# Entry of a diffusion layer: modulation made in columns, its sums shared with VectorE, loads in another order

## The chip, the core and the metric

One core of a Trainium2 chip runs one launch of the kernel. The metric is the device time of that launch in microseconds (us); for the kernel before it is 2418.41, the median of three runs between 2416.87 and 2420.29. TensorE has two clock levels, 1.2 and 2.4 GHz; the profile states the granted clock as a share of the higher one.

## What is computed

A layer of a diffusion backbone works on 2048 latent tokens and 256 context tokens of 1024 channels. Ahead of everything the tokens are normed, scaled and shifted by vectors made from `c` (latent) or `c_ctx` (context), and multiplied by the input weights. In a short form of the reference:

```python
mod = silu(c) @ w_mod + b_mod              # the same with c_ctx; w_mod is 1024 x 6144
shift, scale = mod[0:1024], mod[1024:2048] # the first two of six parts
h = rmsnorm(x, norm_pre_mix) * (1 + scale) + shift
q, k, v, g, z, xbc, dt_f, dt_b = split(h @ w_in)   # context: no q, g, z
# then retention and state-space scans, output projection, mixture of experts
```

## The kernel before

`program` runs six stages one after another; `front` is the first. It makes the modulated tokens and the projections. The tokens are 18 tiles of 128, taken in pairs: nine pairs, which the code counts by `t` (below: tile 0, tile 1). Tile 0 is the context; its two halves are `j` = 0 and 1. All products of the projection are made in three parts, high weights by high tokens, low weights by high tokens, high weights by low tokens, from operands split into a high part (ScalarE copies into the fp32r type) and a low part (VectorE subtracts).

**Entry.** Four chunks of `w_mod`, 1024 x 512 each (2 MB), hold the columns for shift and scale. Before, TensorE multiplies them with `c` and `c_ctx`, each spread over 64 columns of the stationary operand, in 4 x 8 x 2 passes of 512 columns (L817), VectorE copies the rows of results out of PSUM (L933), TensorE turns them into columns, one 128-block at a time with two columns of the identity (L825), and VectorE adds bias, one and gain (L952 to L956). Then ScalarE modulates the turned tokens of tile 0 (`modulate`, L627 and L634) and VectorE makes the low part (`low_h`, L892).

**First weights.** The weights of k, v and q come in twelve pieces of 512 KB, two k-blocks each, into a ring of four slots `w_first`. `load_first(n)` on SP waits until the low part of piece n - 4 is made; `high_first` (L659) is ScalarE's copy, `low_first` (L929) VectorE's subtraction. A product of k needs four low parts, of v eight, of q twelve.

**Order on the engines.** Each engine and the SP queue take their list in order; waits are semaphores written out by hand. TensorE: modulation, the turn of tile 0's first half within it (`turn_x`, L772), the turn of its second half once the first is modulated, then the products of tile 0 (k, k, turn of tile 1's first half, v, v, turn of its second half, dt), then tile 1 and so on. A tile's products wait for its low parts. ScalarE: squares of the rows, conversions, modulation of each half, remaining conversions, the weights of dt (`high(0)`), the squares of tile 1. VectorE: norms, copies, low parts, in the same sense. The turn of tile 1's first half waits for its norm on VectorE, which waits for two small steps on GpSimd after ScalarE's square. SP issues w_mod, tile 0's rows, vectors of bias and gain as columns of four-byte elements, the twelve pieces, dt's weights, and then the rope tables and tile 1's rows (`load_x(1)`), whose second half waits for the turn of tile 0's second half.

## Time and profile before

| | us |
|---|---|
| median of the runs | 2418.41 |
| the profiled execution, its own time | 2429.87 |
| its span | 2428.2 |
| TensorE busy | 2212.7 (91%) |
| VectorE busy | 1399.6 (58%) |
| ScalarE busy | 1055.8 (43%) |
| GpSimd busy | 644.0 (27%) |
| mean granted clock of TensorE | 0.958 |

Rows of the timeline are in microseconds from the span's start; a row with x8 merges eight instructions of one line, and its duration runs from the first's start to the last's end. PE is TensorE's matmul, PEld its weight load, DVE is VectorE, ACT ScalarE, SPq the queue of issues on SyncE. Matmuls overlap at their ends, so a merged row divided by its count gives the distance between starts. A bracket tells how long the engine had been idle and what ended it.

### The profile page before, as it was taken

Reading aid. Unit: us, or ns where it says so; the run is one execution under the profiler, and the core shown is the slowest. Engines: PE = TensorE matmul, PEld = TensorE weight load, DVE = VectorE, ACT = ScalarE, POOL = GpSimd, SP = SyncE. Lnnn points to the kernel's source line nnn. Section 1 sums busy time; section 2 is a strip of 40 time slices with the busy share of each in tenths; the row PEclk is TensorE's granted clock in tenths of the full one; section 3 lists DMA queues with packets and bytes.
Section 4 is the critical chain, followed back from the end, with each engine's and each line's share of the span. In section 5 each row is a group of like instructions: output and inputs, shape, how many; then the busy total and the mean of one; then the engine's idle time right before and its main releaser. Section 6 shows DMA issues by size and latency. Waiting matters only on the chain. (4 is left out here: it accounts for less than half of the span.)

```text
span 2428.2 us, 35328 instructions
## 1 busy us (share of the span) xinstructions
PE 2212.7 (91%) x11572; PEld 1838.4 (76%) x11573; DVE 1399.6 (58%) x2063; ACT 1055.8 (43%) x1517; POOL 644.0 (27%) x646
## 2 busy tenths in 40 slices
PE   7999999999997779997999839999999999999990
PEld 4788888899997668886888727777777777777770
DVE  3422222376555668886577745855666664647776
ACT  3432222243223036664222225745666664546763
POOL 0000000000000658886122232322333233223213
PEclk9999999999998989998999859999999999999995
DMA  8532333655553976664553255987988887758997
GB/s 283 192 153 96 131 127 145 179 167 191 172 175 101 351 285 228 224 222 156 189 192 140 96 148 154 351 261 218 310 257 257 275 255 226 232 164 256 348 350 289
DMA packets 302556, 518.78 MB, mean 214 GB/s; under 512 B 38486, under 2 KB 211062, under 8 KB 297704
## 3 DMA queue, kind: packets, MB, share of 16 engines
q1 hardware_dynamic: 276040, 439.52, 53.7%
q0 software_dynamic: 17216, 44.60, 8.5%
q10 hardware_dynamic: 9216, 33.56, 3.4%
q8 instruction: 51, 0.84, 0.1%
q14 instruction: 33, 0.27, 0.0%
HBM read 397.28 MB, written 129.09 MB: 217 GB/s over the span
## 5 line engine op out<-in xcount | busy, mean ns | idle before, releaser
L2386 DVE TENSOR_TENSOR e_w_low<-e_w_whole,e_w_high 128x2048 fp32r<-128x2048 f32 x192 | 431.3, 2288 | 93.1 <-ACT e_w_high L2338 93.1
L2338 ACT ACTIVATE e_w_high<-e_w_whole 128x2048 fp32r<-128x2048 f32 x192 | 356.4, 1907 | 24.0 <-PEq L1681 12.2
L2292 PE MATMUL e_pG<-e_w_high,e_xT 128*128 128x512 f32 x768 | 306.2, 399 | 1.2 <-ACT e_xT L2331 1.2
L2293 PE MATMUL e_pG<-e_w_low,e_xT 128*128 128x512 f32 x768 | 306.0, 398 | 0.0
L810 PE MATMUL proj_acc<-w_high,hT_high 128*128 128x512 f32 x672 | 264.2, 393 | 3.8 <-DVE hT_low L892 3.8
L810 PE MATMUL proj_acc<-w_low,hT_high 128*128 128x512 f32 x672 | 262.7, 391 | 0.0
L810 PE MATMUL proj_acc<-w_high,hT_low 128*128 128x512 f32 x672 | 262.4, 391 | 0.0
L2311 PE MATMUL e_pY<-e_w_high,e_hT 128*128 128x512 f32 x768 | 225.8, 406 | 0.0
L2296 PE MATMUL e_pG<-e_w_high,e_xT 128*128 128x512 f32 x768 | 195.5, 396 | 0.0
L1076 DVE SCALAR_TENSOR_TENSOR conv_out<-ch,cw,conv_out 128x258 f32<-128x258 f32 x288 | 120.5, 483 | 95.1 <-ACT conv_out L721 94.9
L2292 PEld LDWEIGHTS e_pG<-e_w_high,e_xT 128*128 128x128 f32 x768 | 145.7, 190 | 37.2 <-issue 1.6
L2311 PEld LDWEIGHTS e_pY<-e_w_high,e_hT 128*128 128x128 f32 x768 | 142.5, 190 | 41.1 <-issue 9.6
L2293 PEld LDWEIGHTS e_pG<-e_w_low,e_xT 128*128 128x128 f32 x768 | 145.7, 190 | 35.6
L2296 PEld LDWEIGHTS e_pG<-e_w_high,e_xT 128*128 128x128 f32 x768 | 144.6, 188 | 35.2
L800 PE MATMUL proj_acc<-hT_high,w_high 128*128 128x256 f32 x576 | 164.3, 285 | 0.0
L800 PE MATMUL proj_acc<-hT_low,w_high 128*128 128x256 f32 x576 | 163.6, 284 | 0.0
L800 PE MATMUL proj_acc<-hT_high,w_low 128*128 128x256 f32 x576 | 163.6, 284 | 0.0
L810 PEld LDWEIGHTS proj_acc<-w_high,hT_high 128*128 128x128 f32 x672 | 126.8, 189 | 30.1 <-DVE hT_low L892 4.5
L810 PEld LDWEIGHTS proj_acc<-w_high,hT_low 128*128 128x128 f32 x672 | 126.7, 189 | 26.7
L810 PEld LDWEIGHTS proj_acc<-w_low,hT_high 128*128 128x128 f32 x672 | 126.9, 189 | 25.3
L1889 PE MATMUL r_py<-r_w_high,r_yT 128*128 128x512 f32 x512 | 145.2, 400 | 0.0
L2395 DVE SCALAR_TENSOR_TENSOR e_hid<-e_sg,e_rows_held,e_pG 128x256 f32<-128x256 f32 x96 | 45.8, 477 | 165.0 <-ACT e_sg L2343 161.4
(290 smaller groups left out, 4160.8 us busy)
## 6 DMA issues: line engine op xcount, KB each, us to landing
e_w_whole<-in_moe_w_gate_dram SPq DMA_DIRECT2D x64, 1024.0 KB, 8.0
e_w_whole<-in_moe_w_up_dram SPq DMA_DIRECT2D x64, 1024.0 KB, 10.5
e_w_whole<-in_moe_w_down_dram SPq DMA_DIRECT2D x64, 1024.0 KB, 8.8
by_token<-tok SPq DMA_DIRECT2D x32, 512.0 KB, 3.6
w_in_raw<-in_w_mod_dram SPq DMA_DIRECT2D x32, 512.0 KB, 3.9
m_tok<-by_token SPq DMA_DIRECT2D x16, 768.0 KB, 5.4
s_kv<-by_token SPq DMA_DIRECT2D x20, 512.0 KB, 6.6
modulated_high<-hT_high SPq DMA_DIRECT2D x9, 1024.0 KB, 3.9
```

The costliest lines, as they stand in the source:

```text
L800: m = nc.tensor.matmul(bank[:, b * 2 * P:(b + 1) * 2 * P], a[:, PLACE[c], k, w], h[:, s, k], start=(k == 0 and n == 0), stop=(k == KD - 1 ...
L810: m = nc.tensor.matmul(bank, h[:, s, k, span], (wh if high_ else wl)[:, PLACE[c], k], start=(k == 0 and n == 0), stop=(k == KD - 1 and n = ...
L1076: V.scalar_tensor_tensor(out=v[:, c], in0=chb[:, c, k:k + OUT], scalar=cw[:, k, c:c + 1], in1=v[:, c], op0=ALU.mult, op1=ALU.add).then_inc ...
L1889: m = nc.tensor.matmul(py[:, s, n], yT[:, s, part, k], with_[:, k, n * 512:(n + 1) * 512], start=(k == 0 and part == 0 and with_ is wh), s ...
L2292: nc.tensor.matmul(pG[:, half], xT[:, 0, k], wh[:, half, w], start=(k == 0), stop=False)
L2293: nc.tensor.matmul(pG[:, half], xT[:, 0, k], wl[:, half, w], start=False, stop=False)
L2296: m = nc.tensor.matmul(pG[:, half], xT[:, 1, k], wh[:, half, k * 512:(k + 1) * 512], start=False, stop=(k == KD - 1))
L2311: m = nc.tensor.matmul(pY[:, n], hT[:, part, k], with_[:, 2, c0:c0 + 512], start=(k == 0 and part == 0 and with_ is wh), stop=(k == DE // ...
L2338: nc.scalar.activation(wh[:, third, part], raw[:, third, part], ACT.Copy).then_inc(whs.sem, 1)
L2386: nc.vector.tensor_tensor(wl[:, third, part], raw[:, third, part], wh[:, third, part].bitcast(F32), ALU.subtract).then_inc(wls.sem, 1)
L2395: nc.vector.scalar_tensor_tensor(out=hid[:, half * 256:(half + 1) * 256], in0=sg[:, half], scalar=held[:, 1, 2:3].bitcast(F32), in1=pG[:, ...
```

## The change

The four chunks are loaded in halves, in the order shift 0, scale 0, shift 1, scale 1. A block of 128 columns of `w_mod` is now the stationary operand and the two vectors are a moving operand of two columns (`mod_products`), so that results come out as columns. Two blocks are summed by turns, each in its own PSUM bank, and the two halves of k go to sums of their own, added by VectorE. Of chunks 1 and 2 (in the order of loading) VectorE sums the last two blocks itself, k by k, 256 columns for each of the two vectors (`row_sums`); TensorE then sums over the partitions with a column of ones (`sum_rows`). The bias, the gain, `c` and `c_ctx` are loaded as rows and turned by TensorE (`turn_rows`). Columns are finished in two halves (`columns`), and the first half of tile 0 is modulated, split and made low in halves of 512 columns, around the first four conversions of `w_first`. The second half of tile 0 follows after conversions 4 and 5. SP issues the identity and the vectors first, and tile 1's rows and the rope tables behind the eighth piece instead of behind the twelfth and dt's weights.

```diff
-    NMOD = 4
+    MODS = (0, 2, 1, 3)
+    BY_DVE = (1, 2)
+    SUMS = (2, 4)
...
-        ccol = kit.sb("ccol", [P, 2, KD], stack=st)
-        ncol = kit.sb("ncol", [P, KD], stack=st)
-        bcol = kit.sb("bcol", [P, 2, KD], stack=st)
+        crow = kit.sb("c_rows", [64, P], stack=st)
+        bncol = kit.sb("mod_columns", [P, 3, KD], stack=st)
...
-        wm = [kit.at(f"w_mod{t}", [P, KD, 512], at) for t, at in enumerate((g["w_high_at"], g["w_low_at"], hh_at, hl_at))]
-        shift_scale = kit.at("shift_scale", [P, NMOD * 512], g["w_high_at"])
+        wm = [kit.at(f"w_mod{i}", [P, KD, 512], at) for i, at in enumerate((hh_at, hl_at, g["w_low_at"], g["w_high_at"]))]
         w_first = kit.at("w_first", [P, RING, 2, 512], under)
-        both = kit.at("c_both", [P, KD, P], rope_at)
+        place = kit.places(rope_at)
+        msums = place("mod_sums", [P, 2, 2, 2 * P])
+        ones = place("ones", [P, 1])
...
+        def sums_of(i, half, b, n, c=0, every=False):
+
+            bank = acc[:, SUMS[i // 2] + b % 2, 0:16].rearrange("p (a h q c) -> p a h q c", a=2, h=2, q=2)[:, i % 2, half]
+            return bank if every else bank[:, b // 2, c:c + n]
...
-            for n, src in enumerate((io["c"].rearrange("a d -> (a d)"), io["c_ctx"])):
-                sp.dma_start(ccol[:, n, :], src.rearrange("(k p) -> p k", p=P), allow_slow_non_contiguous=True).then_inc(c_in.sem(0), 16)
             msrc = io["w_mod"].rearrange("o (k p) (n f) -> n p (o k) f", p=P, f=512)
-            sp.dma_start(wm[0][:], msrc[0]).then_inc(wm_in.sem(0), 16)
+
+            def load_mod(i):
+                for half in range(2):
+                    ks = slice(half * 4, half * 4 + 4)
+                    sp.dma_start(wm[i][:, ks], msrc[MODS[i]][:, ks]).then_inc(wm_in.sem(2 * i + half), 16)
+
             sp.dma_start(g["ident"][:, :], io["ident"]).then_inc(ident_in.sem(0), 16)
+            sp.dma_start(crow[0:KD], io["c"].rearrange("a (k p) -> (a k) p", p=P)).then_inc(c_in.sem(0), 16)
+            sp.dma_start(crow[KD:2 * KD], io["c_ctx"].rearrange("(k p) -> k p", p=P)).then_inc(c_in.sem(0), 16)
+            load_mod(0)
+            sp.dma_start(crow[32:32 + 2 * KD], io["b_mod"][:, 0:2 * D].rearrange("o (k p) -> (o k) p", p=P)).then_inc(cols_in.sem(0), 16)
+            sp.dma_start(crow[32 + 2 * KD:32 + 3 * KD], io["norm_pre_mix"].rearrange("o (k p) -> (o k) p", p=P)).then_inc(cols_in.sem(0), 16)
             load_x(0)
-            for t in range(1, NMOD):
-                sp.dma_start(wm[t][:], msrc[t]).then_inc(wm_in.sem(t), 16)
-            sp.dma_start(ncol[:, :], io["norm_pre_mix"].rearrange("o (k p) -> p (o k)", p=P), allow_slow_non_contiguous=True).then_inc(cols_in.sem(0), 16)
-            sp.dma_start(bcol[:].rearrange("p a k -> p (a k)"), io["b_mod"][:, 0:2 * D].rearrange("o (k p) -> p (o k)", p=P), allow_slow_non_contiguous=True).then_inc(cols_in.sem(0), 16)
-            for n in range(len(FIRST)):
+            for i in range(1, len(MODS)):
+                load_mod(i)
+            for n in range(6):
+                load_first(n)
+            sp.wait_ge(summed.sem, summed.at(1))
+            load_rope(0)
+            for n in (6, 7):
+                load_first(n)
+            load_x(1)
+            for n in range(8, len(FIRST)):
                 load_first(n)
             load_w(0)
-            sp.wait_ge(row_acc.sem, row_acc.at(NMOD - 1))
-            load_rope(0)
-            load_x(1)
             load_w(1)
             load_w(2)
...
+            nc.gpsimd.memset(ones[:], 1.0).then_inc(ones_set.sem, 1)
...
-            act.wait_ge(c_in.sem(0), c_in.at(0))
-            nc.scalar.activation(g["csil"][:], ccol[:], ACT.Silu).then_inc(csilu.sem, 1)
+            def modulate_half(half):
+                act.wait_ge(cols.sem, cols.at(half))
+                for k in range(4 * half, 4 * half + 4):
+                    m = nc.scalar.activation(hraw[:, k], xT[:, k], ACT.Identity,
+                                             bias=g["cols"][:, 0, k, 1:2], scale=g["cols"][:, 1, k, 1:2])
+                if half:
+                    m.then_inc(hTm.sem, 1)
+                    act.wait_ge(hTm.sem, hTm.at(0, 1))
+                else:
+                    m.then_inc(hm0.sem, 1)
+                    act.wait_ge(hm0.sem, hm0.at(0))
+                ks = slice(4 * half, 4 * half + 4)
+                nc.scalar.activation(hh[:, 0, ks, 0:P], hraw[:, ks], ACT.Copy).then_inc((hTh if half else hh0).sem, 1)
+
+            act.wait_ge(c_turned.sem, c_turned.at(0, 1))
+            nc.scalar.activation(g["csil"][:].rearrange("p a k -> p (a k)"), acc[:, 0, 0:2 * KD], ACT.Silu).then_inc(csilu.sem, 1)
             for j in range(2):
                 square(0, j)
-            for n in range(6):
+            act.wait_ge(xTd.sem, xTd.at(0, 1))
+            act.wait_ge(ssq.sem, ssq.at(0))
+            modulate_half(0)
+            for n in range(4):
                 high_first(n)
-            act.wait_ge(cols.sem, cols.at(0))
-            modulate(0, 0)
+            modulate_half(1)
+            for n in (4, 5):
+                high_first(n)
+            modulate(0, 1)
             for n in (6, 7):
                 high_first(n)
-            modulate(0, 1)
...
-            pe.wait_ge(spread.sem, spread.at(0))
-            for t in range(NMOD):
-                pe.wait_ge(wm_in.sem(t), wm_in.at(0))
-                for k in range(KD):
-                    m = nc.tensor.matmul(acc[:, t], both[:, k], wm[t][:, k], start=(k == 0), stop=(k == KD - 1))
-                m.then_inc(row_acc.sem, 1)
-                if t == 1:
-                    pe.wait_ge(ident_in.sem(0), ident_in.at(0))
-                    turn_x(0, 0)
-            for t in range(NMOD):
-                pe.wait_ge(row.sem, row.at(t))
-                for b in range(4 * t, 4 * t + 4):
-                    m = nc.tensor.matmul(acc[:, NMOD, 2 * b:2 * b + 2], shift_scale[:, b * P:(b + 1) * P], g["ident"][:, 0:65:64], start=True, stop=True)
-            m.then_inc(turned_mod.sem, 1)
+            def turn_rows(bank, lo, hi):
+                nc.tensor.transpose(acc[:, bank, 0:hi - lo], crow[lo:hi, :], g["ident"][lo:hi, lo:hi]).then_inc(c_turned.sem, 1)
+
+            def mod_products(i, blocks):
+                for half in range(2):
+                    pe.wait_ge(wm_in.sem(2 * i + half), wm_in.at(0))
+                    for two_blocks in blocks:
+                        for k in range(4 * half, 4 * half + 4):
+                            for b in two_blocks:
+                                m = nc.tensor.matmul(sums_of(i, half, b, 2), wm[i][:, k, b * P:(b + 1) * P], g["csil"][:, :, k], start=(k % 4 == 0), stop=(k % 4 == 3))
+                return m
+
+            def sum_rows(n):
+                pe.wait_ge(by_rows.sem, by_rows.at(n))
+                for c in range(2):
+                    for b in (2, 3):
+                        m = nc.tensor.matmul(sums_of(BY_DVE[n], 0, b, 1, c), msums[:, n, c, (b - 2) * P:(b - 1) * P], ones[:], start=True, stop=True)
+                return m
+
+            pe.wait_ge(ident_in.sem(0), ident_in.at(0))
+            pe.wait_ge(c_in.sem(0), c_in.at(0))
+            turn_rows(0, 0, 2 * KD)
+            pe.wait_ge(csilu.sem, csilu.at(0))
+            mod_products(0, ((0, 1), (2, 3)))
+            pe.wait_ge(cols_in.sem(0), cols_in.at(0))
+            turn_rows(1, 32, 32 + 3 * KD)
+            mod_products(1, ((0, 1),))
+            turn_x(0, 0)
+            pe.wait_ge(ones_set.sem, ones_set.at(0))
+            sum_rows(0).then_inc(summed.sem, 1)
+            mod_products(2, ((0, 1),))
+            mod_products(3, ((0, 1), (2, 3)))
+            sum_rows(1).then_inc(summed.sem, 1)
             turn_x(0, 1)
...
-            def leave_row(t):
-                dve.wait_ge(row_acc.sem, row_acc.at(t))
-                V.tensor_copy(shift_scale[:, t * 512:(t + 1) * 512], acc[:, t]).then_inc(row.sem, 1)
+            def row_sums(n):
+
+                i = BY_DVE[n]
+                for k in range(KD):
+                    if k % 4 == 0:
+                        dve.wait_ge(wm_in.sem(2 * i + k // 4), wm_in.at(0))
+                    for c in range(2):
+                        part, scale, to = wm[i][:, k, 2 * P:4 * P], g["csil"][:, c, k:k + 1], msums[:, n, c]
+                        if k == 0:
+                            V.tensor_scalar(to, part, scale, None, ALU.mult).then_inc(by_rows.sem, 1)
+                        else:
+                            dve.wait_ge(by_rows.sem, by_rows.at(n, 2 * (k - 1) + c + 1))
+                            V.scalar_tensor_tensor(out=to, in0=part, scalar=scale, in1=to, op0=ALU.mult, op1=ALU.add).then_inc(by_rows.sem, 1)
+
+            def columns(half):
+                dve.wait_ge(summed.sem, summed.at(half))
+                for b in range(2):
+                    for a in range(2):
+                        V.tensor_tensor(columns_of(half, a, b), sums_of(2 * half + a, 0, b, 2, every=True), bncol[:, a, 4 * half + b:4 * half + 4:2, None].to_broadcast([P, 2, 2]), ALU.add).then_inc(cols.sem, 1)
+                for b in range(2):
+                    for a in range(2):
+                        dve.wait_ge(cols.sem, cols.at(half, 2 * b + a + 1))
+                        n = 1 if 2 * half + a in BY_DVE else 2
+                        to = columns_of(half, a, b)[:, 0:n]
+                        V.tensor_tensor(to, sums_of(2 * half + a, 1, b, 2, every=True)[:, 0:n], to, ALU.add).then_inc(cols.sem, 1)
+                ks = slice(4 * half, 4 * half + 4)
+                to = g["cols"][:, 1, ks]
+                dve.wait_ge(cols.sem, cols.at(half, 8))
+                V.scalar_tensor_tensor(out=to, in0=to, scalar=1.0, in1=bncol[:, 2, ks, None].to_broadcast([P, 4, 2]), op0=ALU.add, op1=ALU.mult).then_inc(cols.sem, 1)
+
+            def columns_of(half, a, b):
+                return g["cols"][:, a, 4 * half + b:4 * half + 4:2]
+
+            def low_half(half):
+                if half:
+                    dve.wait_ge(hTh.sem, hTh.at(0, 1))
+                else:
+                    dve.wait_ge(hh0.sem, hh0.at(0))
+                ks = slice(4 * half, 4 * half + 4)
+                m = V.tensor_tensor(hl[:, 0, ks, 0:P], hraw[:, ks], hh[:, 0, ks, 0:P].bitcast(F32), ALU.subtract)
+                if half:
+                    m.then_inc(hTl.sem, 1)
 
             dve.wait_ge(csilu.sem, csilu.at(0))
-            for n in range(2):
-                V.tensor_copy(both[:, :, n * 64:(n + 1) * 64], g["csil"][:, n, :, None].to_broadcast([P, KD, 64])).then_inc(spread.sem, 1)
             for j in range(2):
                 norm(0, j)
-            leave_row(0)
-            leave_row(1)
+            row_sums(0)
+            dve.wait_ge(c_turned.sem, c_turned.at(0, 2))
+            V.tensor_copy(bncol[:].rearrange("p a k -> p (a k)"), acc[:, 1, 0:3 * KD]).then_inc(bn.sem, 1)
+            dve.wait_ge(bn.sem, bn.at(0))
+            row_sums(1)
+            columns(0)
+            low_half(0)
             for n in range(4):
                 low_first(n)
-            leave_row(2)
-            low_first(4)
-            leave_row(3)
-            low_first(5)
-            turned_cols = acc[:, NMOD, 0:32].rearrange("p (a k c) -> p a k c", a=2, c=2)
-            dve.wait_ge(cols_in.sem(0), cols_in.at(0))
-            dve.wait_ge(turned_mod.sem, turned_mod.at(0))
-            for n in range(2):
-                V.tensor_tensor(g["cols"][:, n], turned_cols[:, n], bcol[:, n, :, None].to_broadcast([P, KD, 2]), ALU.add).then_inc(cols.sem, 1)
-            dve.wait_ge(cols.sem, 2)
-            V.tensor_scalar(g["cols"][:, 1], g["cols"][:, 1], 1.0, None, ALU.add).then_inc(cols.sem, 1)
-            dve.wait_ge(cols.sem, 3)
-            V.tensor_tensor(g["cols"][:, 1], g["cols"][:, 1], ncol[:, :, None].to_broadcast([P, KD, 2]), ALU.mult).then_inc(cols.sem, 1)
-            low_h(0, 0)
+            columns(1)
+            low_half(1)
+            for n in (4, 5):
+                low_first(n)
+            low_h(0, 1)
             for n in (6, 7):
                 low_first(n)
-            low_h(0, 1)
```

## Rows read from the trace of the kernel before

**Rows 1.** The page: its head, and TensorE's busy tenths in 40 equal slices.

```profile
span 2428.2 us, 35328 instructions
...
PE   7999999999997779997999839999999999999990
```

**Rows 2.** TensorE's waits, first 300 us: us in total, times, longest.

```profile
PE proj_acc L810 <- DVE hT_low L892: 3.8, 2, 3.5
PE xT L772 <- DVE xt L885: 1.4, 1, 1.4
```

**Rows 3.** Timeline of TensorE in the entry: start, us, engine, line, operation.

```profile
10.71 16.29 PE L817 MATMUL proj_acc<-w_mod,c_both 128*128 128x512 f32 x32 [10.71 <-DMA w_mod<-in_w_mod_dram]
11.69 0.34 PEld L817 LDWEIGHTS proj_acc<-w_mod,c_both 128*128 128x128 f32 x1 [0.52 <-issue]
48.94 1.94 PE L772 MATMUL xT<-ident,xt 128*128 128x128 f32 x8 [3.87 <-ACT hT_whole L627]
51.20 0.80 PE L810 MATMUL proj_acc<-w_high,hT_high 128*128 128x512 f32 x1 [0.32 <-DVE hT_low L892]
64.57 1.10 PE L772 MATMUL xT<-ident,xt 128*128 128x128 f32 x8 [1.40 <-DVE xt L885]
```

**Rows 4.** Stretches: us; busy of PE, PEld, DVE, ACT, POOL; PEclk, DMA share, GB/s.

```profile
10.70:26.80 16.10, 16.09 (x32) 7.04 (x33) 2.20 (x3) 2.30 (x4) 1.91 (x5) 1.00 1.05 389
45.20:51.20 6.00, 1.95 (x9) 1.58 (x9) 1.88 (x6) 5.27 (x11) 0.00 (x0) 0.57 0.36 110
```

**Rows 5.** Timeline of VectorE and ScalarE in the entry.

```profile
15.63 0.75 DVE L885 TENSOR_SCALAR xt<-xt,stat 128x1024 f32<-128x1024 f32 x1 [0.72 <-POOL stat L209]
45.18 0.26 DVE L952 TENSOR_TENSOR cols<-proj_acc,bcol 128x16 f32<-128x16 f32 x2 [0.87 <-PE proj_acc L825]
45.90 2.90 ACT L627 ACTIVATE hT_whole<-xT,cols 128x128 f32<-128x128 f32 x8 [2.84 <-DVE cols L956]
51.06 2.35 DVE L929 TENSOR_TENSOR w_low<-w_first,w_high 128x1024 fp32r<-128x1024 f32 x2
55.56 3.89 ACT L659 ACTIVATE w_high<-w_first 128x1024 fp32r<-128x1024 f32 x4
61.68 1.06 ACT L615 ACTIVATE hT_whole<-xt 128x1024 f32<-128x1024 f32 x1 [2.03 <-DMA xt<-in_x_dram]
```

**Rows 6.** Timeline of SP's issues in the entry.

```profile
0.92 0.46 SPq L470 DMA_DIRECT2D ccol<-in_c_dram  x1
1.43 0.57 SPq L470 DMA_DIRECT2D ccol<-in_c_ctx_dram  x1
2.06 0.57 SPq L472 DMA_DIRECT2D w_mod<-in_w_mod_dram  x1
2.67 0.97 SPq L473 DMA_DIRECT2D ident<-in_ident_dram  x1
26.15 27.66 SPq L467 DMA_DIRECT2D w_first<-in_w_in_dram  x12
55.80 0.90 SPq L406 DMA_DIRECT2D xt<-in_x_dram  x2
```

**Rows 7.** A later stage: 16 chained sums on TensorE, and its stretch's clock.

```profile
1388.16 3.47 PE L1907 MATMUL r_pl<-r_wr,r_hT 128*128 128x36 f32 x16
1380.70:1400.00 19.30, 10.72 (x48) 10.36 (x48) 15.19 (x70) 3.14 (x9) 4.60 (x6) 0.50 0.14 56
```

**Rows 8.** VectorE's convolution taps: eight of them, and the group (busy, mean ns).

```profile
507.34 3.27 DVE L1076 SCALAR_TENSOR_TENSOR conv_out<-ch,cw,conv_out 128x258 f32<-128x258 f32 x8
L1076 DVE SCALAR_TENSOR_TENSOR conv_out<-ch,cw,conv_out 128x258 f32<-128x258 f32 x288 | 120.5, 483 | 95.1 <-ACT conv_out L721 94.9
```

**Rows 9.** Timeline: operations on 512 columns, ScalarE and VectorE.

```profile
71.18 0.60 ACT L653 ACTIVATE tok<-proj_acc 128x512 f32<-128x512 f32 x1 [1.48 <-PE proj_acc L810]
67.27 0.69 DVE L924 TENSOR_TENSOR tok<-tok,rope_sine_part 128x512 f32<-128x512 f32 x1
```

**Rows 10.** A stretch early in tile 1, columns as in the stretches above.

```profile
83.60:87.00 3.40, 3.40 (x10) 2.64 (x9) 1.48 (x2) 0.04 (x1) 0.00 (x0) 0.51 1.03 419
```

More of the change, by code:

```diff
@@ L316, in front @@
         cols_in = kit.landing("mod_columns_in", dmas=2)
-        wm_in = kit.landing("w_mod_in", NMOD)
+        wm_in = kit.landing("w_mod_in", 2 * len(MODS))
         first_in = kit.landing("w_first_in", RING)
@@ L321, in front @@
         csilu = kit.counter("c_silu")
-        spread = kit.counter("c_spread", 2)
-        row_acc = kit.counter("mod_row_acc")
-        row = kit.counter("mod_row")
-        turned_mod = kit.counter("mod_columns_turned")
-        cols = kit.counter("mod_columns_ready", 4)
+        c_turned = kit.counter("c_rows_turned", 2)
+        bn = kit.counter("mod_columns_copied")
+        ones_set = kit.counter("ones_set")
+        by_rows = kit.counter("mod_sums", 2 * KD)
+        summed = kit.counter("mod_columns_summed")
+        cols = kit.counter("mod_columns_ready", 9)
+        hm0 = kit.counter("hT_first_half_modulated")
+        hh0 = kit.counter("hT_first_half_high")
         consts = kit.counter("constants_set", 4)
@@ L784, in free @@
                 elif p == 0 and t == 0:
-                    pe.wait_ge(cols.sem, cols.at(0))
+                    pe.wait_ge(cols.sem, cols.at(1))
             def products(p, s, o):
```

## The prediction

> **What bounds the kernel now.** I read the page first. TensorE is busy in 91% of the span and nearly every one of the 40 slices after the first shows 9 [rows 1], so the kernel is a queue of TensorE work, and a microsecond taken from the stretch before that queue starts comes off the end unless a wait or a lower clock takes it back. The chain of waits on the page starts from the last instruction and covers only the last stage, so it says nothing of the entry. Next come TensorE's own waits in the first 300 us: beside the entry there are only two kinds, 1.4 us for the rows of tile 1 (turned between the k and the v products of tile 0) and two waits for a tile's low half, the longer of 3.5 us ahead of tile 1 [rows 2]. Then the entry itself: the first product starts at 51.20 [rows 3]. Up to 45 us TensorE works without a break on the modulation [rows 3, 4]; from 45.18 to 51.20 the columns, the modulation of one half and its split follow one another on VectorE and ScalarE while TensorE's granted clock falls to 0.57 on the average [rows 4, 5]. After the change the limits are, in order, the load of w_mod at 389 GB/s [rows 4], VectorE, and then the chain that converts w_first and makes tile 1 ready. The last decides.
>
> **Loads.** Before, w_mod's first issue is at 2.06, behind two vectors; the identity follows and takes 0.97 to issue [rows 6]. After, identity and two vectors go ahead: 0.92 + 0.97 + 0.46 + 0.57 and the gaps make 3.1, so all data come 1.0 later. w_mod's first chunk was there at 10.71 [rows 3]; now 11.7, with its first half 2.7 earlier (1024 KB at 389 GB/s), at 9.0. The context rows (1024 KB) follow, then 2.7 for each half: chunk 1 at 17.1 and 19.8, chunk 2 at 22.5 and 25.2, chunk 3 at 27.9 and 30.6, w_first 0 to 3 from 31.9 to 36.0. That the vectors now come as rows removes issues that held SP until 26.15, when w_first's began [rows 6]. This lets w_first follow w_mod without a break; but ScalarE now serves the modulation ahead of it, so that only makes the room in which the rest fits.
>
> **TensorE's modulation** goes from 64 matmuls of 512 columns and 32 turns (34 us, 10.71 to 45.18) to 96 weight loads with a two-column product, 8 closing sums and two small turns. The trace has no sum of two columns; the nearest rows are 16 chained sums of 36 columns into one bank, 3.47 us where the clock was 0.50 and so 0.21 each [rows 7]. Lower bound: half of it at the high clock; upper bound 0.34, the weight load that began the entry at the low clock, if none overlapped [rows 3]. I take 0.21, as the work is of the same kind and I expect the clock to stay low. The last half's 16 products and 4 sums then end at 30.6 + 20 x 0.21 = 34.8. VectorE asks for them at 39.1 (below): hidden, with 4 us of cover.
>
> **VectorE's sums** are new: 2 x 16 operations on 256 columns, each waiting for the one two before it. The nearest row has the same pattern: eight taps of 258 columns in 3.27, 0.40 apart, though each lasts 0.483 [rows 8]. So 6.4 for each round. VectorE is free when tile 0's rows are normed, 16.38 + 1.0 = 17.4 [rows 5]: first round to 23.8, a small copy, second round to 30.4 (its data are there at 25.2). Bounds: 0.40 below, 0.483 above. The Trainium skill (VectorE: DVE Perf Modes, The DRAIN you can't avoid) says that the next operation doesn't start until the pipe is empty, and (The TRN2 errata) that tiles under 512 elements pay a fixed latency each. By that the step is the whole 0.483; the taps here, 0.40 apart, speak against it.
>
> **Columns** took 0.72 for four operations (45.18 to 45.90, [rows 5]), or 0.18 each; two that don't depend on one another start 0.09 apart (0.26 for two of 0.17). Nine, mostly independent: 0.9 to 1.6, I take 1.2. The rest is halves of known rows: modulation 2.90 / 2 = 1.5 [rows 5], copy to the high part 0.6 and subtraction 0.7 for 512 columns [rows 9].
>
> **The sum, in us from the start.** First columns 31.6; modulated 33.1; high 33.7; low 34.4. Four low parts of w_first at 1.18 (2.35 for two, [rows 5]) 39.1. ScalarE's conversions for them end at about 37.6, so VectorE doesn't wait. Second columns 40.3, modulated 41.8, high 42.4, low 43.1. Meanwhile TensorE turns the other context tile, 1.94 at the low clock [rows 3], to 43.7, and the first product starts there: 7.5 before the 51.20 of now.
>
> That gain doesn't last. The second context tile follows on ScalarE: two conversions (0.97 each, 3.89 for four [rows 5]) to 44.4, modulation 47.3, copy 48.3, then VectorE's low part 49.5 and the low parts of w_first 6 and 7 at 50.7 and 51.9. Their slots are what loads 10 and 11 wait for. Now that pair of low parts ends at 51.06 + 2.35 = 53.41 [rows 5], so the last loads are asked for only 1.5 sooner. From there the path is the same: 6.0 to the last conversion's end (55.56 + 3.89 = 59.45), and with the step weights 59.65 (61.68 - 2.03). Then ScalarE waited 2.03 for tile 1's rows, which were asked for at 55.80 [rows 5, 6]. After, they go out behind the low part 3 and the turn of tile 0, at about 40 and 44; that wait goes. The square starts at 58.15, and TensorE's turn follows it by 2.9 as now (61.68 to 64.57, [rows 3, 5]): 61.05 against 64.57. **Gain 1.5 + 2.0 = 3.5.**
>
> TensorE however ends its two k products, 12.0 long (51.20 to the wait of 1.4 before 64.57), at 55.7. It waits 5.4 there instead of 1.4. After the 3.5 us wait ahead of tile 1 the granted clock was 0.51 from 83.6 to 87.0 [rows 2, 10]: 3.4 us at half speed, 1.7 lost. I take one such loss; bounds are none and two. **Net 3.5 - 1.7 = 1.8.** Tile 1's own wait of 3.5 stays: turn, modulation and split are as before.
>
> **Added waits.** SP waits for both sums behind w_first 5; rope, w_first 6 to 11, tile 1's rows and the step weights stand behind it. It gets there when the second low part is done, about 36.8, after 34.8: no cost. The second half of tile 1's rows waits for tile 0's turn (43.7) with w_first 8 behind it, whose slot isn't free before 44.5 anyway. ScalarE's wait for the first columns has the conversions behind it, counted above. GpSimd's one small fill stands ahead of constants that nobody asks for before the first rows are there. The profiled execution took 2429.87, its span 2428.2, 11.5 over the median of 2418.41; the difference is taken from either: 2428.1 and **2416.6**.
>
> **Rivals.**
> 1. *More of the early start arrives.* If nine column operations take 0.9, the rows of vectors don't delay w_mod, and the longer wait costs no clock, the net is 1.8 + 0.6 + 1.0 + 1.7 = 5.1: 2413.3. The ceiling is the first product's 7.5, 2410.9, if the turn of tile 1 waits for nothing; that needs the chain above to be 5.4 shorter. For it: the loads 10 and 11 find an empty queue. Against: each low part of w_first is a step on VectorE that the change doesn't shorten. Chance 0.30.
> 2. *TensorE becomes the bound of the entry, and the kernel is slower.* Its 104 loads with products start at 9.0 and have 2.3 us of turns among them; they end after 39.1 from 0.267 each on (9.0 + 104 x 0.267 + 2.3). At 0.285 the gain is gone; from 0.33 the loss passes 0.2%. At the 0.34 of an unoverlapped load they end at 46.7, 7.6 late: 2424.2. For it: low clock, and a dependent sum in the shortest possible product. Against: 0.21 with 36 columns in one bank [rows 7]. Chance 0.12.
> 3. *VectorE's sums take their whole duration.* 32 x (0.483 - 0.40) = 2.7 later, with nothing to hide it: 2419.3. Against it stand the taps. Chance 0.07. By the Trainium skill (VectorE: DVE Perf Modes, The DRAIN you can't avoid) this is the expected case.
> 4. *Tile 1 isn't ready sooner.* If its rows still land last, the 2.03 stays and the net is -0.2: 2418.6. Its slowest condition is an issue at 44 that needs 14 us. Chance 0.04.
>
> **How the numbers follow.** The forecast has 0.47: 2416.6, between 2414.9 and 2418.3 by the clock's bounds alone. A measurement of this kernel can tell about 0.2% (4.8 us) from no change. Faster by more is rival 1, 0.30; slower by more rival 2, 0.12; within it the forecast and rivals 3 and 4, 0.58. The range takes in most of rival 1 and the cases of no change: 2410.0 to 2421.5. Above it is most of rival 2, below it a start that is kept whole.
>
> **What would show it.** First product near 43.7, first column operations near 30.4, 16 sums in 6.4; 0.21 between TensorE's loads. Tile 1's turn near 61, with TensorE waiting over 4 us ahead of it for VectorE's norm, ScalarE going from its last conversion to the square without waiting for a transfer, and a granted clock near half in some 3 us behind that wait. If the first product stands near 44 but the turn near 57, rival 1 holds; if VectorE waits for TensorE before the second columns, rival 2. A first product later than 47 or a wait of ScalarE for w_first 0 to 3 would make the working wrong from the start.

## The result: slower, and the profile after

The median is 2432.68 us (2430.87 to 2442.2) against 2418.41 (2416.47 to 2423.15) on the same chip: a ratio of 1.006, 95% interval 1.005 to 1.007. The change costs 12 to 17 us, and the time lies above the predicted range. The profiled execution took 2432.07, its span is 2430.4. The total scatters by some microseconds from run to run, the entry by tenths, so three marks of the entry are used below: the first product, the turn of tile 1's first half, and tile 1's first product. They went from 51.20, 64.57 and 82.79 to 58.10, 75.39 and 95.26.

The page after, head, TensorE's tenths and its granted clock, beside [rows 1]:

```profile
span 2430.4 us, 35608 instructions
...
PE   8899999999998669997999839999999999999890
...
PEclk9999999999999989998999959999999999999995
```

TensorE's first slice rose from 7 to 8: it has not been given less to do, it is busy for longer. Its timeline shows with what (columns as in [rows 3]):

```profile
7.53 13.78 PE L861 MATMUL proj_acc<-csil,w_mod 128*128 128x2 f32 x64 [4.01 <-DMA w_mod<-in_w_mod_dram]
...
21.47 6.99 PE L861 MATMUL proj_acc<-csil,w_mod 128*128 128x2 f32 x32
28.32 1.95 PE L811 MATMUL xT<-ident,xt 128*128 128x128 f32 x8
30.06 1.71 PE L868 MATMUL proj_acc<-ones,mod_sums 128*128 128x1 f32 x8
31.62 20.62 PE L861 MATMUL proj_acc<-csil,w_mod 128*128 128x2 f32 x96
52.10 1.84 PE L868 MATMUL proj_acc<-ones,mod_sums 128*128 128x1 f32 x8
56.51 1.94 PE L811 MATMUL xT<-ident,xt 128*128 128x128 f32 x8 [2.56 <-ACT hT_whole L685]
...
75.39 1.92 PE L811 MATMUL xT<-ident,xt 128*128 128x128 f32 x8 [4.37 <-DVE xt L943]
```

Read the counts first. Chunk 0 has 4 blocks by 8 k-steps, so 32 products, and its row says x64: each product is two matmul instructions, 0.215 apart, so 0.43 us. The 96 products take 13.78 + 6.99 + 20.62 = 41.4 us where 20 were forecast, and the last sum ends at 53.94 instead of 34.8. VectorE and ScalarE, beside [rows 5]:

```profile
16.29 5.62 DVE L1001 SCALAR_TENSOR_TENSOR mod_sums<-w_mod,csil,mod_sums 128x256 f32<-128x256 f32 x14
...
31.80 0.37 DVE L1007 TENSOR_TENSOR cols<-proj_acc,mod_columns 128x4 f32<-128x4 f32 x4 [3.60 <-PE proj_acc L868]
32.48 0.17 DVE L1017 SCALAR_TENSOR_TENSOR cols<-cols,mod_columns 128x8 f32<-128x8 f32 x1
...
53.99 0.37 DVE L1007 TENSOR_TENSOR cols<-proj_acc,mod_columns 128x4 f32<-128x4 f32 x4 [13.45 <-PE proj_acc L868]
...
54.86 1.50 ACT L685 ACTIVATE hT_whole<-xT,cols 128x128 f32<-128x128 f32 x4 [16.15 <-DVE cols L1017]
...
71.36 1.06 ACT L680 ACTIVATE w_high<-w_first 128x1024 fp32r<-128x1024 f32 x1 [1.55 <-DMA w_first<-in_w_in_dram]
72.32 0.29 ACT L659 ACTIVATE w_dt<-w_in_raw 128x128 fp32r<-128x128 f32 x1
72.52 1.04 ACT L636 ACTIVATE hT_whole<-xt 128x1024 f32<-128x1024 f32 x1
```

Both engines stand still ahead of the second columns, VectorE 13.45 and ScalarE 16.15; VectorE's bracket names TensorE's closing sum, ScalarE's the columns that VectorE then makes. The waits after (engine, line, released by: us in total, times, longest), VectorE's up to 77 us and TensorE's in the first 300:

```profile
DVE cols L1007 <- PE proj_acc L868: 17.1, 2, 13.5
...
PE xT L811 <- DVE xt L943: 4.4, 1, 4.4
...
PE proj_acc L849 <- DVE hT_low L950: 3.5, 1, 3.5
```

The last two answer to [rows 2]: the wait ahead of tile 1's turn grew from 1.4 to 4.4, tile 1's own 3.5 stayed. SP's issues, beside [rows 6]:

```profile
2.12 0.96 SPq L484 DMA_DIRECT2D w_mod<-in_w_mod_dram  x2
...
17.32 21.33 SPq L477 DMA_DIRECT2D w_first<-in_w_in_dram  x6
53.98 0.82 SPq L423 DMA_DIRECT2D rope<-in_rope_dram  x2
...
59.26 7.46 SPq L477 DMA_DIRECT2D w_first<-in_w_in_dram  x4
```

SP now stands at its wait for the second sum until 53.98, with six pieces of w_first and tile 1's rows behind it.

**Which clock?** The window 31.60 to 52.10 states a granted clock of 1.00 (busy of PE, PEld, DVE, ACT, POOL; PEclk, DMA share, GB/s), the one after the new wait 0.53:

```profile
31.60:52.10 20.50, 20.50 (x97) 20.50 (x98) 6.13 (x14) 5.92 (x9) 0.00 (x0) 1.00 0.25 87
75.40:79.00 3.60, 3.60 (x13) 3.21 (x14) 2.79 (x6) 1.65 (x5) 0.55 (x1) 0.53 0.95 326
```

The 1.00 can't be relied on here, as the first clock record of this execution comes only at 61.8. The durations tell more. In the kernel before the same turn of eight took 1.04, and it took 1.95 here. Three rows of the kernel before, of which the third is the one that the prediction lacked:

```profile
26.83 1.04 PE L772 MATMUL xT<-ident,xt 128*128 128x128 f32 x8
27.70 13.90 PE L817 MATMUL proj_acc<-w_mod,c_both 128*128 128x512 f32 x32
41.44 3.63 PE L825 MATMUL proj_acc<-ident,shift_scale 128*128 128x2 f32 x32
```

The turns of L825 are 16 calls with 128 columns of weights and a moving operand of two: the very form of the new product. Their row says x32 and 3.63, so 0.227 for each at the high clock, and 0.45 if the clock is halved. So the entry after ran at the low clock; the runs below bear that out with records.

### The profile page after: what moved, and what is told of

It reads as the page before. It is cut to its first block and busy times, and to the rows that moved or that the text cites. A ratio compares the mean times of both kernels' runs of the same rounds, so it can differ in the third digit from the quotient of the medians.

```text
span 2430.4 us, 35608 instructions
## 1 busy us (share of the span) xinstructions
PE 2219.1 (91%) x11686; PEld 1862.7 (77%) x11687; DVE 1409.4 (58%) x2105; ACT 1056.0 (43%) x1518; POOL 648.3 (27%) x647
```

## The experiments

Theory after the result: the price of a two-column product (two instructions, 0.43 at the low clock) makes TensorE the bound of the entry; the rest of the forecast holds behind it. Rivals: the sums wait for one another in PSUM (the order of the products), the clock alone is at fault, or tile 1's rows and the waits of SP cost it.

**The order of requests alone**, in the kernel before:

```diff
-            for n in range(len(FIRST)):
+            for n in range(10):
                 load_first(n)
-            load_w(0)
...
             load_x(1)
+            for n in range(10, len(FIRST)):
+                load_first(n)
+            load_w(0)
```

> The kernel before, with one part of the change alone: SP asks for the rope tables and tile 1's rows behind the tenth piece of w_first and no longer behind the twelfth and dt's weights. The modulation stays as it was. Theory: the 2.03 us that ScalarE waited for these rows ahead of tile 1's square goes, the turn of tile 1 starts near 62.5 and no longer at 64.57, and TensorE's wait there (1.4) ends: about 1.4 to 2.0 less, 2416.4 to 2417.0. Rival: the last conversions of w_first, which now queue behind the rows, take the place of the wait, and nothing changes (2418.4).

ScalarE goes from the last conversion to tile 1's square without the 2.03 of [rows 5], and TensorE's 1.4 of [rows 2] are gone (ScalarE's timeline):

```profile
59.16 0.29 ACT L640 ACTIVATE w_dt<-w_in_raw 128x128 fp32r<-128x128 f32 x1
59.36 1.04 ACT L617 ACTIVATE hT_whole<-xt 128x1024 f32<-128x1024 f32 x1
```

The turn of tile 1 comes at 62.40 and tile 1 at 80.64, 2.15 sooner. Of this 0.59 stood there at the first product already (50.61 against 51.20), which the edit doesn't touch, so the edit is worth 1.6. The total doesn't show it: 2422.13 against 2420.88, ratio 1.001 [0.9999, 1.0022]. The step as predicted is right in the entry, and it isn't what made the change slow; 2 us are below what this total can tell.

**Products of one sum in a row**, so that no two banks alternate:

```diff
-                        for k in range(4 * half, 4 * half + 4):
-                            for b in two_blocks:
+                        for b in two_blocks:
+                            for k in range(4 * half, 4 * half + 4):
```

> The changed kernel with four products of one sum in a row and then four of the other, and no longer by turns in two banks. Theory A (count and clock): the distance stays 0.215, the modulation's last sum ends near 54 and the time is that of the changed kernel, about 2432. Theory B (a dependent sum waits for the one before it, and turns hide that): the distance grows, by at least a quarter, and the time with it by 10 us or more.

A single run took 2437.94. TensorE's rows keep their durations to the hundredth (timeline):

```profile
7.59 13.78 PE L861 MATMUL proj_acc<-csil,w_mod 128*128 128x2 f32 x64 [3.84 <-DMA w_mod<-in_w_mod_dram]
...
31.69 20.62 PE L861 MATMUL proj_acc<-csil,w_mod 128*128 128x2 f32 x96
```

The rival of dependent sums falls; the banks of their own, taken by turns, show no gain here, at the low clock.

**Fewer such products.** VectorE sums the last two blocks of all four chunks; TensorE is left with 64 products:

```diff
-    BY_DVE = (1, 2)
+    BY_DVE = (0, 1, 2, 3)
...
-            mod_products(0, ((0, 1), (2, 3)))
+            mod_products(0, ((0, 1),))
...
-            mod_products(3, ((0, 1), (2, 3)))
+            mod_products(3, ((0, 1),))
```

> The changed kernel with VectorE summing two of the four blocks of all four chunks and not of two: VectorE takes two more rounds of 16 operations (6.2 us each, the first one ahead of the norms), TensorE loses 32 of its 96 products and gets two more closing sums. Theory A: TensorE is the bound at two instructions per product, so 64 fewer instructions save 13.8 and the closing sums cost 3.7: the last sum comes near 44 in place of 53.9, the first product near 48, and the kernel is near 2423. If instead VectorE were the bound, 12.4 us more of its work would make it 12 later: 2445.

```profile
27.28 13.79 PE L864 MATMUL proj_acc<-csil,w_mod 128*128 128x2 f32 x64
40.93 3.55 PE L871 MATMUL proj_acc<-ones,w_in_raw 128*128 128x1 f32 x16
```

TensorE's timeline: the last sum ends at 44.5 instead of 53.9, the first product comes at 48.63 instead of 58.10, tile 1's at 85.17 instead of 95.26. Taking 32 products away moved the front by 10 us, which the price of 0.43 gives (13.8, less 3.4 for 8 more closing sums). The ratio is 1.0045 [1.0028, 1.0061], 2430.86 us where 2423 had been expected. Tile 1 starts only 2.4 later than in the kernel before, the total is 10.0 longer; those other 7.6 us arise behind tile 1's start and were not explained.

**The clock alone, in three steps.** Twelve products of the identity ahead of the first sum; then also 24 products of 512 columns among the two-column ones; then, in place of those 24, twelve of 256 columns. Nothing reads the added products.

```diff
+            for n in range(12):
+                nc.tensor.matmul(acc[:, 0, 0:P], g["ident"][:, :], g["ident"][:, :], start=True, stop=True)
             mod_products(0, ((0, 1), (2, 3)))
...
+                            if k % 2:
+                                nc.tensor.matmul(acc[:, 0], g["ident"][:, :], wm[i][:, k], start=True, stop=True)
...
+                            if k % 4 == 1:
+                                nc.tensor.matmul(acc[:, 0, 0:256], g["ident"][:, :], wm[i][:, k, 0:256], start=True, stop=True)
```

> The changed kernel with 12 products of the identity by itself (128 columns) ahead of the first product of the modulation, in time in which TensorE waits for w_mod anyway, and nothing between the products. Theory A (two-column products don't hold TensorE's clock): the clock is up when the modulation starts, its first products stand 0.11 apart, and within a few us the distance is 0.215 again for the rest; first product near 55 to 58. Rival (the clock was only never raised): the distance stays 0.11, the last sum ends near 35, and the first product comes near 41.

> The changed kernel with 24 products of 512 columns between those of two columns, and 12 of the identity by itself ahead of the first, all into a bank that nobody reads: extra work that only keeps TensorE occupied. Theory A: the modulation on TensorE takes 41 us because each of the 96 products is two instructions and the clock is low (0.215 apart); with the wide products the clock rises, 192 x 0.11 + 48 x 0.215 = 31 us, the last sum comes near 40 and the first product near 44 to 46, and the kernel is near 2420. Theory B: the distance of 0.215 is not the clock's but that of the dependent sums or of PSUM; then the wide products only add 10 to 20 us, and the kernel is at 2440 or more.

> The changed kernel with the 12 identity products ahead and 12 products of 256 columns between those of two columns, into a bank that nobody reads (the run before had 24 of 512). Theory A: if the clock stays up, 192 x 0.11 + 12 x 0.43 = 26 us, the last half of w_mod lands near 29 and the last sum ends near 35; VectorE then asks for it later than it is there, near 36. First product near 41, tile 1's turn 17 later near 58, tile 1's first product near 78 against 82.8 before the change: about 5 us less than before. If the clock falls between the wide products, the last sum is near 50 and the kernel slower than before.

With the twelve ahead alone, windows (columns as above):

```profile
7.70:11.00 3.30, 3.30 (x32) 3.30 (x31) 0.00 (x0) 0.00 (x0) 0.00 (x0) 1.00 1.05 398
11.20:50.00 38.80, 38.80 (x184) 38.73 (x183) 19.95 (x49) 8.22 (x13) 1.78 (x4) 0.50 0.69 251
```

Here the clock has records, from 7.7 on. It was high for 3.4 us, in which the last of the twelve and the first two-column products ran, and then 0.50, although TensorE was busy for all of the 38.80. In this low stretch the same rows have the same 0.215 for an instruction as in the changed kernel, which settles its clock. The first product came at 56.51, as theory A had it, and tile 1 at 94.51, 0.75 sooner; a single run took 2435.79.

With 24 products of 512 columns among them (timeline, and a window):

```profile
9.09 0.95 PE L861 MATMUL proj_acc<-csil,w_mod 128*128 128x2 f32 x8
9.90 1.10 PE L863 MATMUL proj_acc<-w_mod,ident 128*128 128x512 f32 x2
10.84 0.95 PE L861 MATMUL proj_acc<-csil,w_mod 128*128 128x2 f32 x8
...
30.47 1.04 PE L811 MATMUL xT<-ident,xt 128*128 128x128 f32 x8
...
30.00:54.00 24.00, 24.00 (x146) 17.93 (x144) 6.12 (x14) 5.92 (x9) 0.00 (x0) 1.00 0.30 102
```

The clock stayed high up to 56.6, and the two-column product fell to 0.20 (9.09 to 9.90 for four), the turn of eight to 1.04. But each added one takes 0.94 from its start to the next product (9.90 to 10.84), over 22 us in all. The expectation had 0.43, two instructions of 0.215; that price was too low, as the rows of L817 above give 0.87 for such a product (13.90 for 16). The last sum ends at 54.2, as without them: ratio 1.0074 [1.0055, 1.0092]. With twelve of 256 columns the clock was high from 8.8 to 12.3 and low until 70.3:

```profile
8.80:12.20 3.40, 3.40 (x31) 3.35 (x30) 0.00 (x0) 0.65 (x1) 0.00 (x0) 1.00 1.04 401
12.40:60.00 47.60, 47.60 (x204) 45.56 (x203) 20.03 (x49) 7.38 (x13) 1.79 (x4) 0.50 0.54 195
```

The last sum ended at 62.7 (near 50 had been expected if the clock fell), the first product came at 66.82, ratio 1.0078 [1.0063, 1.0093]. So the low clock doubles the price of a two-column product. The twelve ahead alone gave 1.6 us at the last sum (52.36 for 53.94); the 24 kept the clock and cost what it gave back, and the twelve of 256 columns did not keep it.

**Tile 1's squares sooner.** The squares and norms of tile 1 go ahead of the last four conversions, on top of the kernel with twelve of 256 columns:

```diff
+            for j in range(2):
+                square(1, j)
             for n in range(8, len(FIRST)):
...
             for t in range(LAST_TURN):
-                for j in range(2):
+                for j in range(2 if t else 0):
                     square(t + 1, j)
```

(and the same for `norm` on VectorE)

> The same, and ScalarE takes the squares of tile 1's rows and VectorE their norms ahead of the last four conversions of w_first, where they stood behind them. Theory: the turn of tile 1 waited for these conversions, the loads of the last two and the squares in a row; with the squares ahead it waits for the rows alone, and starts when the two k products end, near 52. Tile 1's first product near 72, about 10 less than before the change. Rival: the wait moves to the v products or to the bank of dt, and tile 1 starts near 78 as in the run without this step.

```profile
79.64 1.03 PE L813 MATMUL xT<-ident,xt 128*128 128x128 f32 x8
```

The first product stays (66.81), the turn of tile 1 comes at 79.64 without a wait instead of 83.95, tile 1 at 97.82 instead of 103.80: 6.0 sooner, ratio 1.0067 [1.0053, 1.008] instead of 1.0078. The wait of 4.4 ahead of the turn thus comes from ScalarE's order of work, as the prediction's chain had it, and not from the transfer of tile 1's rows: the square stood behind the last conversions and what these wait for.

**Back to wide products.** The changed order of loads, the halves and the rows of vectors stay; the sums go back to 512 columns (both vectors spread over the stationary operand, no sums on VectorE), with the twelve products ahead; ScalarE and VectorE also take tile 0's second half ahead of pieces 4 and 5, no longer behind them. Then the same with tile 1's squares sooner.

```diff
+            def wide(i):
+                for k in range(KD):
+                    if k % 4 == 0:
+                        pe.wait_ge(wm_in.sem(2 * i + k // 4), wm_in.at(0))
+                    m = nc.tensor.matmul(acc[:, i], both[:, k], wm[i][:, k], start=(k == 0), stop=(k == KD - 1))
+                m.then_inc(row_acc.sem, 1)
...
+            wide(0)
+            wide(1)
             turn_x(0, 0)
+            turn_mod(0)
+            turn_mod(1).then_inc(summed.sem, 1)
+            wide(2)
+            wide(3)
+            turn_mod(2)
+            turn_mod(3).then_inc(summed.sem, 1)
```

> The changed kernel's loads (identity and vectors first, as rows; chunks in halves, shift and scale of one half together; tile 1's rows behind the eighth piece) with the products of the kernel before: c and c_ctx spread over the stationary operand, 512 columns of w_mod moving, rows copied out by VectorE and turned; 12 identity products ahead of the first; VectorE sums nothing. Theory (the two-column form lost by its low clock): the clock is high from the first chunk on, a chunk takes 6.9 us and a half lands every 2.7, so the last product ends 3.5 after the last landing near 29, at 32 to 34. First product 38 to 40; turn of tile 1 near 56; tile 1's first product 74 to 76 against 82.8 before the change; 7 to 9 less than before it. Rival: the loads or VectorE's low parts hold the first product at 45 or later.

> The same with the squares and norms of tile 1's rows ahead of the last four conversions. Theory: the turn of tile 1 then waits for nothing, near 50, and tile 1's first product comes at 68 to 70: 12 to 15 less than before the change (ratio 0.994). Rival: rows or conversions aren't there, the turn waits till 56 as without this step.

TensorE's timeline of the first of the two:

```profile
9.01 7.34 PE L854 MATMUL proj_acc<-w_mod,c_both 128*128 128x512 f32 x16
...
16.45 7.13 PE L854 MATMUL proj_acc<-w_mod,c_both 128*128 128x512 f32 x16
...
26.00 13.98 PE L854 MATMUL proj_acc<-w_mod,c_both 128*128 128x512 f32 x32
39.82 2.00 PE L860 MATMUL proj_acc<-ident,w_in_raw 128*128 128x2 f32 x16
```

The four chunks follow one another from 9.01 without waiting for data: 4 x 7.0 and the turns between them end at 39.8, where 32 to 34 had been expected, so TensorE is the bound here too. (Four times the expected 6.9, from 9.0 on, already make 36.6.) First product 47.74, then 7.3 us of waiting for tile 1's norm, tile 1 at 87.40 (74 to 76 expected): ratio 1.0015 [1.0005, 1.0025]. With the squares sooner that wait is gone, tile 1 starts at 77.84 (68 to 70 expected), 4.95 ahead of the kernel before, and the ratio is 0.9986 [0.9974, 0.9999].

**Both halves of the idea.** Wide products, and VectorE's sums of two blocks in chunks 1 and 2, so that TensorE's products there have 256 columns. VectorE also makes the second columns behind the first low part of w_first and no longer behind the fourth; the diff shows TensorE's part alone:

```diff
+                    w = 2 * P if i in BY_DVE else 4 * P
-                    m = nc.tensor.matmul(acc[:, i], both[:, k], wm[i][:, k], start=(k == 0), stop=(k == KD - 1))
+                    m = nc.tensor.matmul(acc[:, i, 0:w], both[:, k], wm[i][:, k, 0:w], start=(k == 0), stop=(k == KD - 1))
```

> Edit: the kernel with wide products, loads in halves and early squares, and now VectorE sums the last 256 columns of chunks 1 and 2 itself (32 operations, 0.40 apart as in the changed kernel), so that TensorE's wide products there have 256 columns. Theory: in the version without sharing the 4 x 7.0 us of TensorE were the bound from 9.1 to 39.8. With two chunks halved TensorE is again limited by the data: chunk 3's second half lands at about 30.6 and half of a chunk's products takes 3.5, so the wide products end at 34 to 35 instead of 39.8; the second columns come near 38.5 instead of 43.8, the first product at 42 to 43 instead of 47.5, tile 1's first product at 73 to 75 instead of 77.8. The time is then 8 to 10 us under that of the kernel before, ratio 0.996 to 0.997. Rival: loads 8 to 11 of w_first, which land at 60 to 63 in the version without sharing, become the bound: the first product comes early, but tile 1 starts at 77 to 78 all the same and the ratio stays at 0.9986.

```profile
15.44 1.99 PE L867 MATMUL proj_acc<-w_mod,c_both 128*128 128x256 f32 x8 [0.27 <-DMA w_mod<-in_w_mod_dram]
18.16 1.99 PE L867 MATMUL proj_acc<-w_mod,c_both 128*128 128x256 f32 x8 [0.73 <-DMA w_mod<-in_w_mod_dram]
...
30.54 3.70 PE L867 MATMUL proj_acc<-w_mod,c_both 128*128 128x512 f32 x8 [0.18 <-DMA w_mod<-in_w_mod_dram]
...
45.25 0.39 PE L856 MATMUL proj_acc<-w_high,hT_low 128*128 128x512 f32 x1
45.48 0.39 PE L856 MATMUL proj_acc<-w_high,hT_high 128*128 128x512 f32 x1
```

In its timeline TensorE now waits for w_mod, three times and 1.2 us in all: it keeps up with the loads. The wide products end at 34.2, the first product starts at 41.11 (42 to 43 expected), tile 1 at 71.83 (73 to 75 expected): 10.96 ahead of the kernel before. 2412.98 us against 2422.26, ratio 0.9962 [0.9948, 0.9976]: under both kernels. Against the version without sharing the first product comes 6.4 sooner. Of this 5.2 is the end of TensorE's sums and turns (36.4 for 41.6), which is the sharing; the other 1.2 arises behind it, where VectorE's order was changed as well, and the two weren't run apart.

All runs with medians, in us; the last column is the difference of medians on the same chip:

| run | first product | tile 1's first product | moved against before | time against before |
|---|---|---|---|---|
| the change | 58.10 | 95.26 | +12.5 | +14.3 |
| order of requests alone | 50.61 | 80.64 | -2.2 | +1.3 |
| 24 products of 512 columns added | 58.36 | 95.80 | +13.0 | +15.4 |
| 64 products on TensorE | 48.63 | 85.17 | +2.4 | +10.0 |
| twelve of 256 columns added | 66.82 | 103.80 | +21.0 | +19.1 |
| the same, squares sooner | 66.81 | 97.82 | +15.0 | +15.2 |
| wide products | 47.74 | 87.40 | +4.6 | +4.3 |
| the same, squares sooner | 47.53 | 77.84 | -5.0 | -3.5 |
| wide and shared | 41.11 | 71.83 | -11.0 | -9.3 |

In eight of the nine the time follows tile 1's start to within 3.5 us, so the entry accounts for most of it; in the run with 64 products it doesn't.

## Why the prediction was wrong, point by point

**The step that failed** is "I take 0.21, as the work is of the same kind", and with it "The last half's 16 products and 4 sums then end at 30.6 + 20 x 0.21 = 34.8 ... hidden, with 4 us of cover". A product costs 0.43. Two things went wrong in it. The x16 of [rows 7] was read as sixteen calls; a call in fp32 is two instructions, so it was eight, 0.43 each. That could be seen from [rows 3], whose x32 stands for the 16 products of two chunks; the prediction itself counts the old work in instructions (64 and 32, for 32 products and 16 turns) and the new in calls (96). And "the trace has no sum of two columns" passed over the turns of L825 at 41.44, in the entry itself, with operands of the same form: 0.227 at the high clock. With the low clock, which the prediction did expect, rival 2's own formula gives 9.0 + 104 x 0.45 + 2.3 = 58.1, which is 19.0 after the 39.1 at which VectorE asks, and 2416.6 + 19.0 = 2435.6; measured 2432.68. The first product came 14.4 later than forecast (58.10 for 43.7) and tile 1's turn 14.3 later (75.39 for 61.05), which is nearly all of the miss. The upper bound of 0.34, "the weight load ... if none overlapped", was no upper bound, since it too was the price of one of two instructions.

**Rival 2**, given 0.12, is what happened: VectorE waits for TensorE before the second columns, the sign it had named.

**The loads** came sooner than forecast: w_mod's first issue at 2.12 instead of 3.1, TensorE's start at 7.53 instead of 9.0. The identity's issue took 0.40, not the 0.97 of [rows 6], once it went first.

**VectorE's sums** held: fourteen in 5.62, 0.40 apart, while the group shows 479 ns for each (line, form, count, then busy us and mean ns, then idle time before):

```profile
L1001 DVE SCALAR_TENSOR_TENSOR mod_sums<-w_mod,csil,mod_sums 128x256 f32<-128x256 f32 x28 | 11.2, 479 | 0.0
```

Rival 3 falls. The Trainium skill (VectorE: DVE Perf Modes, The DRAIN you can't avoid) has the next operation begin when the pipe is empty, and adds that one which isn't held starts earlier. These rows, 0.40 apart, agree with the addition and not with the rule by which rival 3 would be the expected case.

**First columns** at 31.80 where 30.4 was forecast. VectorE would have been ready at 28.2; already here it waited 3.60 for TensorE. That the two figures lie near is luck.

**The chain behind** held almost to the tenth. From the first product to tile 1's turn 17.35 was forecast, 17.29 measured. TensorE's wait there was 4.4 (5.4 forecast, since its two k products took 12.9 and not 12.0), with one low stretch, 0.53 behind it; tile 1's first product moved 1.65 us more than its turn, where 1.7 was forecast. One term agrees partly by luck. The 6.0 from low part 7 to the end of the last conversion were read as the path of load 11, but in the kernel before ScalarE did its last four conversions without a wait ([rows 5], 3.89 for four), so its own list set that end. After, from 66.32 to 72.42, it was the load, for which ScalarE waited 1.55: 6.1. ScalarE went from dt's weights at 72.32 to the square at 72.52 without waiting for tile 1's rows; the squares-sooner runs show that this chain is what the turn waits for.

**The added waits** were put at no cost, since SP would get to its wait after 34.8. With TensorE late SP stood there until 53.98, a consequence of the failed step. ScalarE later waited for pieces 8 to 11, 3.5 us in all, but SP's stand isn't shown as the cause: the last two could be asked for only when low parts 6 and 7 were made (65.2 and 66.32), as the ring of four slots wants it, and SP was through with piece 11 at 66.72. For pieces 8 and 9 it stays open, as no run takes these waits away by themselves.

## What to carry to other kernels

Before a row's duration is divided by its count, work out from the code how many calls the row holds; an fp32 product here is two matmul instructions, each with its own weight load. Look for the new operation's exact form among the small helpers of the same stage before taking a price from a later one. Turning a wide product round so that it has few moving columns saved nothing here, where the instruction's own cost and the low clock were what was left; sharing part of a still wide product with VectorE did save time, on top of moving the work that then came last (here tile 1's squares).

## What the runs showed of the hardware

Two-column products, with one turn of eight and some closing sums among them, ran back to back for 38.80 us at a granted clock of 0.50 with TensorE busy throughout; before that it had been 1.00 for 3.4 us, from the last products of the identity on. With 24 products of 512 columns among them it was 1.00 up to the last sum, with twelve of 256 columns 0.50 from 12.3 on.

The price of an fp32 product didn't follow its columns when these were few: at the low clock it was 0.43 for 2 columns as for 36 (3.47 for eight, [rows 7]); at the high clock 0.23 for 2 columns (3.63 for 16 turns), 0.50 for 256 (1.99 for four), 0.87 for 512 (13.90 for 16). A product of rounded operands with 512 columns starts 0.23 after the one before it (45.25 to 45.48), so fp32 costs 3.8 times as much there. The Trainium skill (FP8 and Floating Point Precision, TensorE Precision Notes) states four passes through the array for true fp32, and the 3.8 agrees; with two columns the rows give a price for each instruction, 0.11 at the high clock and 0.215 at the low one.
